# Three rounded products in place of one full-precision product in the second mixer and for the layers' latents

### What is the reference?

```python
# each of the two layers, inside hybrid_layer
qm = (rmsnorm(mq, mla_q_norm) @ mla_w_uq).reshape(B, S, MLA_HEADS, MLA_QK)
kv = (rmsnorm(mkv, mla_kv_norm) @ mla_w_ukv).reshape(B, S, MLA_HEADS, MLA_NOPE + MLA_DV)

# the second block, inside hybrid_layer_2
hx = modulate(rmsnorm_2(x, norm1_g), sh1, sc1)
hc = modulate(rmsnorm_2(xc, norm1_g), csh1, csc1)
dq_x, dk_x, dv_x, rq_x, rk_x, rv_x, rg_x = project_heads(hx, w_in)
dq_c, dk_c, dv_c, rq_c, rk_c, rv_c, rg_c = project_heads(hc, w_in)
...
ret_c, ret_x = bidir_retention(rq_c, rk_c, rv_c, rq_x, rk_x, rv_x, logg_f, logg_b)
y_x = mixer_merge(att_x, ret_x, rg_x, lam_init, dattn_norm_g, ret_norm_g, w_out)
x = x + g1[:, None] * y_x
```

### What was edited?

The latents and their weights, the mixer's normed inputs and weights, and the mixed heads and output weights are each split into a rounded part and a remainder. ScalarE copies to the rounded part, VectorE subtracts it from the original to get the remainder, and TensorE makes three matmuls for each one before. The rounded weights of the mixer go into two buffers for the projections and four for the output; the remainders take the place of the originals. Around this the mixer is put in another order: the norm of the context follows the first projection unit, the decay tables are made among the last twelve weight slots of the projections from tables that arrive in five transfers, and the sums and rows of the attention heads' norm are made within the retention steps.

```diff
+    plan.append(("lathigh",))
...
+LATE = ([(UQ0 + t, 384 * (t % 2), 384) for t in range(12)] + [(UK0 + t, 512 * (t // 2 % 2), 512) for t in range(0, 8, 2)]
+        + [(UV0 + CH * half, 512 * k, 512) for half in range(2) for k in range(KVL)])
+
+
+def late_piece(i, k=0):
+    return i - UQ0 if i < UK0 else 12 + (i - UK0) // 2 if i < UV0 else 16 + KVL * ((i - UV0) // CH) + k
+
+
+def late_free(n):
+
...
+        lat_high = over("lat_high", [P, QL + KVL, S], arena_at + 28 * 512 * 4)
+        lat_low = over("lat_low", [P, QL + KVL, S], lat_at)
+        late_high = over("late_high", [P, 4, 512], arena_at + 33 * 512 * 4)
...
                             t = i - UQ0
-                            pe.wait_ge(s["lat_done"], QL)
-                            w = slot(SLOT_AT[("proj", i)])
+                            pe.wait_ge(s["late_lo"], late_piece(i) + 1)
+                            slot(SLOT_AT[("proj", i)])
+                            wh, wl = late_high[:, late_piece(i) % 4, :], ring_low[:, SLOT_AT[("proj", i)] % RING, :]
                             for k in range(QL):
+                                if i == UQ0:
+                                    pe.wait_ge(s["lat_lo"], k + 1)
                                 o = (t % 2) * QL * P + k * P
-                                last = mm(b[:], w[:, o:o + P], lat[:, k, :], start=(k == 0), stop=(k == QL - 1))
+                                first = mm(b[:], wh[:, k * P:(k + 1) * P], lat_high[:, k, :], start=(k == 0), stop=False)
                                 if k == 0:
-                                    release(last)
+                                    release(first)
+                                mm(b[:], wl[:, o:o + P], lat_high[:, k, :], start=False, stop=False)
+                                last = mm(b[:], wh[:, k * P:(k + 1) * P], lat_low[:, k, :], start=False, stop=(k == QL - 1))
                             used = t % 2 == 1
                         elif i < UV0:
...
                             half, c = divmod(i - UV0, CH)
-                            w = slot(SLOT_AT[("proj", i)])
+                            slot(SLOT_AT[("proj", i)])
+                            wl = ring_low[:, SLOT_AT[("proj", i)] % RING, :]
                             for k in range(KVL):
-                                last = mm(b[:], lat[:, QL + k, c * P:(c + 1) * P], w[:, k * 512:(k + 1) * 512],
-                                          start=(k == 0), stop=(k == KVL - 1))
+                                pe.wait_ge(s["late_lo"], late_piece(i, k) + 1)
+                                wh = late_high[:, late_piece(i, k) % 4, :]
+                                lh, ll = (x[:, QL + k, c * P:(c + 1) * P] for x in (lat_high, lat_low))
+                                first = mm(b[:], lh, wh, start=(k == 0), stop=False)
                                 if k == 0:
-                                    release(last)
+                                    release(first)
+                                mm(b[:], lh, wl[:, k * 512:(k + 1) * 512], start=False, stop=False)
+                                last = mm(b[:], ll, wh, start=False, stop=(k == KVL - 1))
                             used = c == CH - 1
...
+                    def late(i):
+
+                        for n, (tile, at, width) in enumerate(LATE):
+                            if tile == i + 3:
+                                j = SLOT_AT[("proj", tile)]
+                                act.wait_ge(w_ready[j % RING], 16 * (j // RING + 1))
+                                if n == 0:
+                                    act.wait_ge(s["ada_v"], ADA_LAYER + ADA_BOTH)
+                                if n >= 4:
+                                    act.wait_ge(s["proj_mm"], late_free(n))
+                                af(late_high[:, n % 4, 0:width], ring[:, j % RING, at:at + width], ACT.Copy
+                                   ).then_inc(s["late_hi"], 1)
+
+                    def lathigh():
+                        for k in range(QL + KVL):
+                            act.wait_ge(s["lat_done"], k + 1)
+                            af(lat_high[:, k, :], lat[:, k, :], ACT.Copy).then_inc(s["lat_hi"], 1)
...
+                    def late(i):
+                        for n, (tile, at, width) in enumerate(LATE):
+                            if tile == i + 3:
+                                j = SLOT_AT[("proj", tile)] % RING
+                                dve.wait_ge(s["late_hi"], n + 1)
+                                v.tensor_tensor(ring_low[:, j, at:at + width], ring[:, j, at:at + width],
+                                                late_high[:, n % 4, 0:width], ALU.subtract).then_inc(s["late_lo"], 1)
...
+        x_high = over("x_high2", [P, KD, S], arena_at)
+        c_high = over("c_high", [P, KD, NC_], rv_at)
+        h_low = over("h_low", [P, KD, NT], hT_at)
+        ring_low = over("ring_low2", [P, RING2, SLOT], ring_at)
+        in_high = over("in_high", [P, 2, SLOT], mixed_at)
+        out_high = over("out_high", [P, 4, SLOT], arena_at + 2048 * 4)
+        mixed_high = over("mixed_high2", [P, 2 * AH, S], Fx_at)
+        mixed_low = over("mixed_low2", [P, 2 * AH, S], mixed_at)
+
+        def weight_high(j):
+            return in_high[:, j % 2, :] if j < WO0 else out_high[:, j % 4, :]
+
...
-                sp_.dma_start(dist, const2[:, 1152:NCONST2]).then_inc(s["dist_in"], 16)
+                sp_.dma_start(arena[:, 4096:4096 + 2 * FX], const2[:, Z_DF:Z_DB]).then_inc(s["distf_in"], 16)
+                sp_.dma_start(distb, const2[:, Z_DB:Z_MB]).then_inc(s["distb_in"], 16)
+                sp_.dma_start(crossf, const2[:, Z_CF:Z_CB]).then_inc(s["crossf_in"], 16)
+                sp_.wait_ge(s["norm_sum"], 1)
+                sp_.dma_start(maskb, const2[:, Z_MB:Z_CF]).then_inc(s["maskb_in"], 16)
+                sp_.wait_ge(s["ctx_add"], KD - 1)
+                sp_.dma_start(crossb, const2[:, Z_CB:NCONST2]).then_inc(s["crossb_in"], 16)
...
+                def context_norm():
+                    pe.wait_ge(s["ctx_add"], KD - 1)
+                    norm_columns(nc, s, bank, one, sqc, NC_ // P, 8).then_inc(s["norm_sum"], 1)
+                    norm_rows(pe, nc, s, bank, ident, 1, hr, CH, 5)
+                    pe.wait_ge(s["norm_rec"], 1)
+                    norm_rows(pe, nc, s, bank, ident, 2, hcr, NC_ // P, 3)
...
                 for u, (sl, a, n) in enumerate(UNITS):
                     if u >= 2:
                         wait_evicted(pe, u - 2)
-                    w = slot(sl)
+                    slot(sl)
+                    wh, wl, b = weight_high(sl), ring_low[:, sl % RING2, :], bank[u % 2][:, 0:n]
+                    hh = x_high if a == NC_ else c_high
+                    pe.wait_ge(s["w_high_a"], sl + 1)
                     for k in range(KD):
                         if u == 0:
                             pe.wait_ge(s["h_ready"], k + 1)
                         if u == CTX_UNIT:
                             pe.wait_ge(s["h_ready"], KD + k + 1)
-                        last = mm(bank[u % 2][:, 0:n], w[:, k * P:(k + 1) * P], hT[:, k, a:a + n], start=(k == 0),
-                                  stop=(k == KD - 1))
+                        first = mm(b, wh[:, k * P:(k + 1) * P], hh[:, k, 0:n], start=(k == 0), stop=False)
                         if k == 0:
-                            release(last)
+                            release(first)
+                    pe.wait_ge(s["w_low_v"], sl + 1)
+                    for k in range(KD):
+                        mm(b, wl[:, k * P:(k + 1) * P], hh[:, k, 0:n], start=False, stop=False)
+                    for k in range(KD):
+                        if u == 0:
+                            pe.wait_ge(s["h_low_v"], k + 1)
+                        if u == CTX_UNIT:
+                            pe.wait_ge(s["h_low_v"], KD + k + 1)
+                        last = mm(b, wh[:, k * P:(k + 1) * P], h_low[:, k, a:a + n], start=False, stop=(k == KD - 1))
                     last.then_inc(s["proj_mm"], 1)
                     if u + 1 == UP or UNITS[u + 1][0] != sl:
                         held.append(sl)
+                    if u == 0:
+                        context_norm()
                     for n_r in range(len(ROPES)):
-                        if rope_unit(n_r) == u - 1:
+                        if rope_unit(n_r) == u - 2:
                             rope(pe, n_r)
                 for n_r in range(len(ROPES)):
-                    if rope_unit(n_r) >= UP - 1:
+                    if rope_unit(n_r) >= UP - 2:
...
+                                hh = c_high[:, k, t * P:(t + 1) * P] if t < 2 else x_high[:, k, (t - 2) * P:(t - 1) * P]
+                                cols = slice(kk * 512, (kk + 1) * 512)
+                                first = mm(bank[2 + t], hh, wh[:, cols], start=(k == 0), stop=False)
                                 if kk == 0:
-                                    release(last)
+                                    release(first)
```

(168 more changed lines are left out.)

258 lines of the change are left out of this document (138 added, 120 removed).

### Where does the old version spend its time?

The page is one execution under the profiler, slowest core; times in us unless marked ns, Lnnn a source line. Parts: engine busy times, 40 slices in busy tenths (PEclk is TensorE's granted clock), DMA queues, the critical chain, the costliest instruction groups (busy, mean ns, idle before and its releaser), DMA issues. The chain is left out here.

```text
span 2738.2 us, 31365 instructions
## 1 busy us (share of the span) xinstructions
PE 2478.7 (91%) x10462; PEld 1721.7 (63%) x10462; DVE 1416.6 (52%) x2344; ACT 1060.0 (39%) x1702; POOL 341.5 (12%) x352
## 2 busy tenths in 40 slices
PE   4798999999579899999969998996899999999985
PEld 3688976457468897645735444354576667667654
DVE  4676523443467652444342227324766666666646
ACT  3521344322252134432220205101266676667650
POOL 0000001210000000111000000000133334334320
PEclk9899999999689999999979999996999999999998
DMA  4122213102212231310231110012699999999957
GB/s 175 54 101 93 102 53 123 39 31 85 102 47 100 93 108 46 125 37 31 89 128 46 62 39 1 0 39 85 236 346 358 357 354 347 358 357 356 363 192 270
DMA packets 87949, 405.85 MB, mean 148 GB/s; under 512 B 18689, under 2 KB 22913, under 8 KB 69249
## 3 DMA queue, kind: packets, MB, share of 16 engines
q1 hardware_dynamic: 67968, 370.82, 36.9%
q0 software_dynamic: 19872, 33.60, 3.3%
HBM read 399.11 MB, written 46.14 MB: 163 GB/s over the span
## 5 line engine op out<-in xcount | busy, mean ns | idle before, releaser
L2534 DVE TENSOR_TENSOR weights_low<-expert_weights,weights_high 128x1024 fp32r<-128x1024 f32 x272 | 327.6, 1225 | 159.1 <-ACT weights_high L2286 158.8
L2286 ACT ACTIVATE weights_high<-expert_weights 128x1024 fp32r<-128x1024 f32 x272 | 288.0, 1060 | 124.4 <-PE ps L2179 103.9
L421 PE MATMUL bank<-x_high,half_high 128*128 128x512 f32 x608 | 254.4, 418 | 22.0 <-ACT x_high L736 12.5
L442 PE MATMUL bank<-mixed_high,half_high 128*128 128x512 f32 x608 | 248.5, 413 | 1.6 <-DVE mixed_high L964 1.6
L2200 PE MATMUL ps<-expert_weights,gT 128*128 128x512 f32 x544 | 246.1, 595 | 1.5 <-ACT gT L2302 1.5
L424 PE MATMUL bank<-x_high,ring_low 128*128 128x512 f32 x608 | 247.0, 406 | 0.0
L2177 PE MATMUL ps<-weights_high,xb_parts 128*128 128x512 f32 x544 | 243.0, 447 | 3.1 <-DVE xb_parts L2540 3.1
L2178 PE MATMUL ps<-weights_low,xb_parts 128*128 128x512 f32 x544 | 216.1, 397 | 0.0
L2179 PE MATMUL ps<-weights_high,xb_parts 128*128 128x512 f32 x544 | 216.1, 397 | 0.0
L972 DVE TENSOR_TENSOR ring_low<-ring,half_high 128x512 fp32r<-128x512 f32 x152 | 101.8, 689 | 162.8 <-ACT half_high L747 161.9
L2364 POOL COPY toki<-tok_all 128x1 int32 (+1 forms) x70 | 82.0, 1172 | 674.2 <-DVE tok_all L2529 669.1
(11 more groups left out here) (475 smaller groups left out, 4389.7 us busy)
## 6 DMA issues: line engine op xcount, KB each, us to landing
expert_weights<-in_expert_up SPq DMA_DIRECT2D x68, 2048.0 KB, 11.8
ring<-in_stream SPq DMA_DIRECT2D x160, 512.0 KB, 3.5
expert_weights<-in_expert_down SPq DMA_DIRECT2D x68, 1024.0 KB, 7.2
lat<-in_ada SPq DMA_DIRECT2D x48, 512.0 KB, 4.6
expert_weights<-expert_rows SPq DMA_DIRECT2D x8, 2048.0 KB, 20.0
xT<-x_kept SPq DMA_DIRECT2D x2, 2048.0 KB, 7.8
x_kept<-xT SPq DMA_DIRECT2D x8, 512.0 KB, 3.9
expert_weights<-in_stream SPq DMA_DIRECT2D x6, 512.0 KB, 5.8
```

The costliest lines, as they stand in the source:

```text
L421: ins = mm(b, weight_high(i, k), x_high[:, k, :], start=(k == 0), stop=False)
L442: last = mm(b[:], wh, x_low[:, k, :], start=False, stop=(k == KD - 1))
L2286: af(hup[:, cols], wup[:, u % UN, cols], ACT.Copy).then_inc(s["hup_a"], 1)
L2534: v.tensor_tensor(lup[:, u % UN, cols], wup[:, u % UN, cols], hup[:, cols], ALU.subtract).then_inc(s["lup_v"], 1)
```

### How fast was the old version?

| what | value |
|---|---|
| time, median of 3 runs | 2742.74 us (2741.67 to 2744.27) |
| time of the profiled execution | 2740.04 us |
| span of the profiled execution | 2738.2 us |
| TensorE matmul busy | 2478.7 us (91%) |
| TensorE weight load busy | 1721.7 us (63%) |
| VectorE busy | 1416.6 us (52%) |
| ScalarE busy | 1060.0 us (39%) |
| GpSimd busy | 341.5 us (12%) |
| mean granted TensorE clock | 0.939 |

### Did it help?

New time over old: 0.9869, so faster.

| what | before | after |
|---|---|---|
| time, median | 2742.2 us | 2704.55 us (2701.34 to 2710.17) |
| ratio of the times | | 0.9869, 95% interval 0.9853 to 0.9884 |
| span of the profiled execution | 2738.2 us | 2705.7 us |
| TensorE matmul busy | 2478.7 us | 2432.9 us |
| VectorE busy | 1416.6 us | 1505.1 us |

The account below looks back on a forecast made before the run. TensorE was taken to bound the kernel where the change acts, as long as ScalarE and VectorE keep up with the rounding. The terms 51 + 4 + 15 + 3 - 3 = 70 us gave 2673 us, 8 times in 10 between 2650 and 2705.

Parts of the forecast that it names:

- one on the 256 context columns: Mixer's 48 products with 256 columns: rounding them should give about 4 us.
- The step that gives a product's price: Mixer's 288 products: 0.87 us each in full precision, 0.69 as three rounded matmuls, so 51 us less.
- The term of the latents: Latents' stages of both layers: 136 products would give 23 us, 15 counted because ScalarE and VectorE set the pace for a while.
- The term of the projections: Mixer's start and projections: 28 us forecast from cheaper products; the 128 projections had taken 112.6 us in full precision.
- rounding chains at the output and the seams: Mixer's output and its seams: rounding chains there cost back 3 us.
- the mixer's start: Start of the mixer: counted as even, no longer behind the context's norm but waiting for rounded parts and remainders.
- the 3 us gained by the move: Attention heads' norm work moved into the retention: 3 us gained.
- The way in which it could have ended slower: Mixer's 24 weight slots expose 2.5 us each, 60 us, plus 25 in latents' stages, lower clock: about 2758 us; slower 0.03.

### Why was the prediction right in its direction and wrong in its size?

**The main cause of the gain.** Where TensorE was the limit and stayed it, three rounded products of 512 columns, started 0.23 us apart, took 0.69 us in place of 0.87. The mixer's value rows fell from 83.3 to 68.2 us and its output products from 55.1 to 44.3; 16 and 11 us were forecast and 15.1 and 10.8 came. A projection unit of eight products fell from 6.87 to 5.55 us, one on the 256 context columns from 3.45 to 2.87 (3.5 us over six, where 4 were forecast). The step that gives a product's price was right here. With the latents' products alone changed the kernel took 2739.97 us, ratio 0.999 (0.9978 to 1.0001), so of the 37.6 us the mixer brought about 35, as the difference.

**The term of the latents, forecast 15 us, measured 3.** The prediction took 23 us by the price of the products and gave up 8, because ScalarE and VectorE were busy for 13.3 and 12.2 of the first 18 us of the stage. It failed in looking at the first 18 us alone and at busy time alone, and this is the larger mis-sized term. What holds the stage lies later and is a chain: the copies out of query tiles 8 to 11 wait until VectorE has done all LRU scans, and each rotary product waits for VectorE's work on the one before. At 0.86 us a product TensorE had covered both, the second only just: the rotary products on the query tiles stood 2.69 us apart with 2.58 us of TensorE's work between them. At 0.69 us a product that work is 2.25 us, and TensorE stands still. In the changed kernel the longest of these waits was 1.90 us: ahead of the multiplication that it ends on, VectorE had to make one of the new subtractions, 0.98 us, and that multiplication took 1.76 us beside GpSimd, where 0.74 was usual before. The length of one latents' stage as the work around it was taken out, with the same number of matmuls of the same shapes in all four (the kernel of the last cell also had the mixer's softplus chain and tables moved, which come after the stage):

| latents' stage | LRU and rotary work whole | on 16 of 512 columns |
|---|---|---|
| weights copied and subtracted | 62.7 us | 54.5 us |
| first four copies only | 59.2 us | 52.8 us |

The LRU and rotary work costs 8.2 us, the rounding work 3.5 us in the first layer (3.1 in the second), both together 9.9, and what is left is near the 52.5 us that the stage before gives with the new price. So the 20 us by which the two stages fell short of the price are mostly old work uncovered, and to a smaller part new work added. How the 8.2 us divide between the scans, the rotary chain and ScalarE's part of the LRU was not tested.

**The term of the projections, forecast 28 us, measured 13.3.** Two things make up 15 us.

- About 10 us are waits that the new order of VectorE's and ScalarE's work brought. The softplus chain, some twenty small instructions that pass between the two engines, stands at the fifth weight slot ahead of a rotary embedding, and the tables at slots 12 and later stand ahead of evictions and of the rounding of the next slots. With the softplus chain moved to slot 12 and the tables to slots 16 to 23 the stretch from the first projection product to the first value row's fell from 139.3 to 129.2 us. The prediction put 3 us on rounding chains at the output and the seams and nothing on waits inside the projections, without a reason. This is the second mis-sized term. Behind the softplus chain TensorE stood once for 3.45 us, and its granted clock over the next 10 us was 0.83:

```profile
1450.47 1.10 PE L1555 MATMUL ps<-dk,rot 128*128 128x512 f32 x2 [3.45 <-DVE tmp L2073]
```

  ScalarE's timeline of the changed kernel shows the table chain; bracketed is the idle time before an instruction and what ended it:

```profile
1511.73 1.06 ACT L1840 ACTIVATE in_high<-ring 128x1024 fp32r<-128x1024 f32 x1 [0.55 <-PE ps L1642]
1512.81 1.28 ACT L1886 ACT_TABLE_LOAD   x1
1521.10 0.95 ACT L1886 ACTIVATE Fx<-Fx 128x896 f32<-128x896 f32 x1 [7.01 <-DVE Fx L2081]
1522.07 1.28 ACT L1880 ACT_TABLE_LOAD   x1
1523.37 0.60 ACT L1880 ACTIVATE mixed<-ps 128x512 f32<-128x512 f32 x1
1523.86 1.05 ACT L1840 ACTIVATE in_high<-ring 128x1024 fp32r<-128x1024 f32 x1
```

  ScalarE stands 7 us on a table that VectorE makes only after two rotary embeddings and a subtraction, loads a function table for the exponential and another for the silu, and only then empties the bank and rounds the next slot's weights. TensorE has to wait, here 1.68 us and at the first value row 1.74 us more:

```profile
1521.38 2.00 PE L1653 MATMUL ps<-h_low,in_high 128*128 128x512 f32 x8
1525.05 2.10 PE L1642 MATMUL ps<-x_high,in_high 128*128 128x512 f32 x8 [1.68 <-ACT in_high L1840]
```

  A function table load took 1.28 us wherever the traces show one. The Trainium skill, in "ScalarE: Activation LUTs", section "Table sets: the hidden batching unit", advises to batch activations by the set of functions; the trace agrees, with two loads, 2.6 us, for each slot that has an exponential and a silu.

- About 3 us are the price before: the prediction divided the 112.6 us of busy time by 128 products and got a saving of 24 us, but a unit of eight steady products saves 1.32 us, 21 us over the 16 units; the busy time also holds the slow start of the stage and the end of its last matmul. The rest, 1 to 2 us, lies in the mixer's start, which was forecast as even and was nearly that.

**Attention, retention and the heads' norm, forecast 0, measured a loss of 4.5 us.** Moving half of the heads' norm into the retention was to gain 3 us, which the rounding at the output was to cost again. With the norm put back, the retention's 24 steps took 49.7 us at clock 1.00 and the tail behind them 23.9 us, 73.6 us in all; moved, it is 73.2. So the step that failed is the 3 us gained by the move: it brought 0.4. Before the change the tail was 20.6 us long, 3.3 us less than with the norm put back, which fits the 3 us counted for the rounding of the heads; no run took that rounding out. The granted clock is lower where the norm's narrow matmuls stand: 0.75 in the tail before, 0.79 in the tail with the norm put back, and in the changed kernel 0.72 and 0.77 in the second and third 10 us of the retention, where the full-precision products around them run through that clock too. The 2 us in attention follow the granted clock: the same stage took 96.0 us at 0.88, 97.6 at 0.84, 99.6 at 0.81 and 102.8 at 0.78 in four of the kernels. That the clock is the cause is argued from these four and from the instructions being the same. Why the clock differs in it was not settled.

**The way in which it could have ended slower did not come.** The rounding of the mixer's weights was to expose 2.5 us of each of its 24 slots. In the changed kernel TensorE waited for rounded weights or their remainder twice, 1.7 us each, both behind the tables. With the tables moved no projection slot after the first waited for its weights.

With the LRU and rotary work, the rounding of the latents' weights, the softplus chain and the tables all out of TensorE's way the kernel took 2682.37 us, ratio 0.9783 (0.9755 to 0.981). The latents' stages took 52.8 us each there, where the price gives 52.5, and the projections 129.2. Its traced execution, at 2681.89 us, lost about 10 us in a retention stretch of 82.8 us at clock 0.77, for a reason that stays open. So the price of the products was sound by the stages, and most of the miss is in waits for VectorE and ScalarE: work that the slower products had covered, and the order in which the change put the mixer's side work.

### What carries over to other kernels?

When a matmul stage that is 100% busy gets cheaper by a fifth, what follows can be set by the chains that it had covered and not by the busy shares of the other engines, as in the latents' stage here: write down, for each thing that the stage's matmuls wait for (bank emptied, operand made), when it is ready in the trace of before, and compare that with when the faster stage will ask for it. An in-order engine that both feeds the matmuls and does side work should do the side work where nothing that the matmuls need stands behind it; here moving it shortened one stretch by 10 us, and the kernel's median by about 5, which is not clear of noise.

### What did the runs show of the hardware?

Some of VectorE's instructions got slower beside GpSimd's, and more so after the change. In the latents' stage GpSimd splits the mixed heads while VectorE makes the rotary embedding. Between 486 and 496 us after the change VectorE's timeline is:

```profile
489.71 1.76 DVE L1267 TENSOR_TENSOR arena<-arena,CST 128x512 f32<-128x512 f32 x1
491.39 0.68 DVE L1268 TENSOR_TENSOR arena<-bank,CST 128x512 f32<-128x512 f32 x1
492.10 1.73 DVE L1269 TENSOR_TENSOR arena<-arena 128x512 f32<-128x512 f32 x1
494.23 0.69 DVE L1267 TENSOR_TENSOR arena<-arena,CST 128x512 f32<-128x512 f32 x1 [0.40 <-PE bank L681]
```

and GpSimd's, over the same time:

```profile
489.32 1.60 POOL L1356 TENSOR_TENSOR mixed_low<-mixed,mixed_high 128x512 fp32r<-128x512 f32 x1
490.87 1.07 POOL L1354 CAST mixed_high<-mixed 128x512 fp32r<-128x512 f32 x1
492.02 1.27 POOL L1356 TENSOR_TENSOR mixed_low<-mixed,mixed_high 128x512 fp32r<-128x512 f32 x1
```

The rotary multiplication of two tiles in SBUF takes 0.69 us at best and up to 1.78; over the eight on query tiles the median is 1.37, where it was 0.74 before the change. The one that reads PSUM and a single SBUF tile stays at 0.68 us in all ten cases. The Trainium skill, "SBUF — State Buffer", section "SBUF: two separate sides", has VectorE and GpSimd share a port pair that a VectorE instruction with two SBUF inputs needs against a GpSimd instruction that reads SBUF; the trace agrees, with 0.68 us for the one-input form and up to 1.78 for the other. With the LRU and rotary work cut to 16 columns the same multiplication took 0.17 us at best and still up to 1.13, which looks like a wait for GpSimd's instruction and not like a slower pace. What these waits beside GpSimd cost the kernel was not measured by itself.
